# A two-part fp32 feed-forward: hidden activations kept on chip, down products one output block at a time

**Trace summary.** The page is one execution under the profiler, slowest core; times in us unless marked ns, Lnnn a source line. Parts: engine busy times, 40 slices in busy tenths (PEclk is TensorE's granted clock), DMA queues, the critical chain, the costliest instruction groups (busy, mean ns, idle before and its releaser), DMA issues. The chain is left out here.

```text
span 1972.1 us, 34566 instructions
## 1 busy us (share of the span) xinstructions
PE 1951.2 (99%) x12830; PEld 1700.3 (86%) x12830; DVE 1215.8 (62%) x1950; ACT 897.7 (46%) x1435; POOL 223.2 (11%) x234
## 2 busy tenths in 40 slices
PE   9999999999999999999999999999999999999998
PEld 6777888777787788998898999999998999999997
DVE  5554443354443655546666677897668667777665
ACT  5444322244432544435554444764445444655443
POOL 1000100111121001201111001000001000201000
PEclk8999999999999999999999999999999999999999
DMA  7221343411234322343355555455555555445553
GB/s 308 94 73 65 128 160 129 139 65 65 73 105 150 113 95 97 113 144 108 129 171 182 182 187 183 145 174 186 182 187 196 181 184 188 161 159 183 181 184 115
DMA packets 79426, 289.18 MB, mean 147 GB/s; under 512 B 8912, under 2 KB 9168, under 8 KB 79312
## 3 DMA queue, kind: packets, MB, share of 16 engines
q1 hardware_dynamic: 77760, 282.13, 41.9%
q0 software_dynamic: 1120, 4.72, 0.8%
q10 hardware_dynamic: 432, 0.72, 0.1%
HBM read 286.49 MB, written 1.05 MB: 146 GB/s over the span
## 5 line engine op out<-in xcount | busy, mean ns | idle before, releaser
L1990 DVE TENSOR_TENSOR w_lo<-raw,w_hi 128x1024 fp32r<-128x1024 f32 x484 | 597.0, 1239 | 300.4 <-ACT w_hi L1677 298.9
L1677 ACT ACTIVATE w_hi<-raw 128x1024 fp32r<-128x1024 f32 x484 | 507.2, 1054 | 392.4 <-PE bank L2634 237.4
L2640 PE MATMUL bank<-h,w_hi 128*128 128x512 f32 x1376 | 491.0, 399 | 1.0 <-DVE h L2148 0.7
L2632 PE MATMUL bank<-h,w_hi 128*128 128x512 f32 (+1 forms) x1344 | 474.8, 353 | 4.3 <-DVE w_lo L1990 1.5
L2633 PE MATMUL bank<-h,w_hi 128*128 128x512 f32 (+1 forms) x1344 | 453.3, 337 | 0.0
L2634 PE MATMUL bank<-h,w_lo 128*128 128x512 f32 (+1 forms) x1344 | 452.7, 337 | 0.0
L2642 PE MATMUL bank<-h,w_lo 128*128 128x256 f32 x1376 | 386.2, 281 | 0.0
L2640 PEld LDWEIGHTS bank<-h,w_hi 128*128 128x128 f32 x1376 | 258.7, 188 | 61.7 <-DVE h L2148 1.4
L2632 PEld LDWEIGHTS bank<-h,w_hi 128*128 128x128 f32 x1344 | 254.6, 189 | 60.3 <-issue 30.0
L2634 PEld LDWEIGHTS bank<-h,w_lo 128*128 128x128 f32 x1344 | 254.8, 190 | 28.2
L2633 PEld LDWEIGHTS bank<-h,w_hi 128*128 128x128 f32 x1344 | 255.3, 190 | 21.8
(11 more groups left out here) (261 smaller groups left out, 2369.6 us busy)
## 6 DMA issues: line engine op xcount, KB each, us to landing
raw<-in_weights SPq DMA_DIRECT2D x516, 512.0 KB, 3.3
early<-in_first SPq DMA_DIRECT2D x10, 512.0 KB, 13.5
bias<-in_rpb POOLq DMA_DIRECT2D x8, 384.0 KB, 3.3
early_o<-in_first SPq DMA_DIRECT2D x4, 512.0 KB, 16.5
x<-in_tokens SPq DMA_DIRECT2D x3, 512.0 KB, 7.4
work<-in_first SPq DMA_DIRECT2D x2, 512.0 KB, 15.9
out<-cols_out SPq DMA_DIRECT2D x4, 256.0 KB, 2.9
con<-in_consts SPq DMA_DIRECT2D x1, 544.0 KB, 17.9
```

The costliest lines, as they stand in the source:

```text
L1677: nc.scalar.activation(w_hi[:, n % SPLIT, :], raw[:, t % RAW, :], ACT.Copy).then_inc(hi_ready, 1)
L1990: dve.tensor_tensor(w_lo[:, t % RAW, :], raw[:, t % RAW, :], w_hi[:, SPLIT_NO[t] % SPLIT, :].bitcast(F32), ALU.subtract).then_inc(lo_ready, 1)
L2632: nc.tensor.matmul(dst, w_hi[:, SPLIT_NO[t] % SPLIT, at], hi, start=start, stop=False, skip_group_check=shared)
L2640: nc.tensor.matmul(bank[:, :], w_hi[:, SPLIT_NO[t] % SPLIT, at], h[:, k, 0:BOTH], start=k == 0, stop=k == KC - 1, skip_group_check=True)
```

**Old kernel.**

| what | value |
|---|---|
| median of 3 runs | 1974.02 us (1968.16 to 1974.66) |
| the profiled execution: time, span | 1973.84 us, 1972.1 us |
| TensorE (PE) busy, matmuls | 1951.2 us (99%), 12830 |
| VectorE (DVE) busy | 1215.8 us (62%) |
| ScalarE (ACT) busy | 897.7 us (46%) |
| GpSimd (POOL) busy | 223.2 us (11%) |
| mean granted TensorE clock | 0.995 |
| DMA, mean rate | 147 GB/s |

**Computes.**

```python
def swiglu(x, w_in, w_out):
    g, u = jnp.split(x @ w_in, 2, axis=-1)
    return (jax.nn.silu(g) * u) @ w_out

def second_block(x, ...):
    h = x
    for i in range(DEPTH):                       # DEPTH = 2
        h = h + 0.5 * swiglu(rms_norm_2(h, ffn1_norm[i]), ffn1_w_in[i], ffn1_w_out[i])
        ...
        h = h + m                                # a recurrent or a spatial-gating mixer
        h = h + 0.5 * swiglu(rms_norm_2(h, ffn2_norm[i]), ffn2_w_in[i], ffn2_w_out[i])
    return rms_norm_2(h, final_norm)
```

**Change tried.** All gate and up tiles of a feed-forward come first, then its 22 down tiles. The hidden activations of all 22 chunks stay in SBUF, high and low part side by side (`hid`, laid over buffers of the mixers). The down weights are laid out anew on the host: output block 0 with its 22 chunks, then output block 1, and so on, in two alternating banks; each block is added to the residual in two halves when its sum is complete. A down block takes two matmuls (512 and 256 columns) in place of three of 256. Within a tile, the eight high-weight matmuls come first and the eight low-weight ones behind them (the first gate tile of a feed-forward keeps the pairs); the first group waits for the high part of the tile alone. The feed-forward loops of ScalarE and VectorE and the down products of TensorE are written out without a loop. The first scaling of the gate by the norm's row factor moves from VectorE to GpSimd, which already does the second.

```diff
-            def halves(bank, w, k):
-                t, blk = w
-                at = slice(P * blk, P * blk + P)
-                nc.tensor.matmul(bank[:, :], w_hi[:, SPLIT_NO[t] % SPLIT, at], h[:, k, 0:BOTH], ...)
-                return nc.tensor.matmul(bank[:, 0:SEQ], w_lo[:, t % RAW, at], h_hi[:, k, 0:SEQ], ...)
+            def high_half(bank, t, j, both, start, stop):
+                at = slice(P * j, P * j + P)
+                return nc.tensor.matmul(bank[:, :], w_hi[:, SPLIT_NO[t] % SPLIT, at], both, ...)
+            def low_half(bank, t, j, hi, stop):
+                at = slice(P * j, P * j + P)
+                return nc.tensor.matmul(bank[:, 0:SEQ], w_lo[:, t % RAW, at], hi, ...)
...
                     for k in range(KC):
                         if first:
                             pe.wait_ge(h_lo_ready, norm.chunks[k].h + 1)
-                        if in_one(which, i):
-                            ins = three(bank[:, 0:SEQ], (t, k), h_hi[:, k, 0:SEQ], h_low[:, k, :], ...)
-                        else:
-                            ins = halves(bank, (t, k), k)
+                        high_half(bank, t, k, h[:, k, 0:BOTH], k == 0, k == KC - 1)
+                        if first:
+                            ins = low_half(bank, t, k, h_hi[:, k, 0:SEQ], k == KC - 1)
+                    if not first:
+                        pe.wait_ge(lo_ready, base + (SPLIT_NO[t] + 1))
+                        for k in range(KC):
+                            ins = low_half(bank, t, k, h_hi[:, k, 0:SEQ], k == KC - 1)
                     ins.then_inc(tile_used, 1)
...
-                    for dc in dcs:
-                        dst = out_bank[dc // 2][:, SEQ * (dc % 2):SEQ * (dc % 2) + SEQ]
-                        ins = three(dst, (t, dc), hid_hi[:, i % 2, :], hid_lo[:, i % 2, :], ...)
+            def down_step(st):
+                f, t = st.u.n, st.tile
+                blocks = [divmod(KC * st.at + j, FC) for j in range(KC)]
+                pe.wait_ge(hi_ready, SPLIT_NO[t] + 1)
+                for j, (d, i) in enumerate(blocks):
+                    if d == 0:
+                        pe.wait_ge(hid_lo_ready, FC * f + i + 1)
+                    elif i == 0 and d >= 2:
+                        pe.wait_ge(down_added, KC * f + d - 1)
+                    high_half(T[d % 2], t, j, hid[:, i, :], i == 0, i == FC - 1)
+                pe.wait_ge(lo_ready, SPLIT_NO[t] + 1)
+                for j, (d, i) in enumerate(blocks):
+                    ins = low_half(T[d % 2], t, j, hid[:, i, 0:SEQ], i == FC - 1)
+                    if i == FC - 1 and j < KC - 1:
+                        ins.then_inc(down_full, 1)
+                ins.then_inc(tile_used, 1)
...
+            def down_residual_step(st):
...
+                dve.scalar_tensor_tensor(out=v, in0=b[:, SEQ:BOTH], scalar=0.5, in1=v, op0=ALU.mult, op1=ALU.add)\
+                    .then_inc(half_added, 1)
+                dve.wait_ge(half_added, KC * f + d + 1)
+                dve.scalar_tensor_tensor(out=v, in0=b[:, 0:SEQ], scalar=0.5, in1=v, op0=ALU.mult, op1=ALU.add)\
+                    .then_inc(down_added, 1)
...
+                for i in range(2, FC):
+                    up_sum(i)
+                    mult(i)
+                    split(ahead + ffn_tile("u", i) + 1)
+                    if i < FC - 1:
+                        gate_sum(i + 1)
+                        low(i)
+                        split(ahead + ffn_tile("u", i + 1))
```

More of the change, by code:

```diff
@@ L40 @@
 SPLIT = 4
-ROUND = 4
+ROUND = 6
 AHEAD = 3
@@ L97, in tile_order @@
         for f in (0, 1):
[L98 to L101, removed]
+            for i in range(FC):
+                out += [("ffn_g", layer, f, i), ("ffn_u", layer, f, i)]
+            out += [("ffn_o", layer, f, r) for r in range(FC)]
             if f == 0 and layer == 0:
@@ L158, in lay_out_weights @@
         elif kind == "ffn_o":
-            out[t] = a[f"ffn{n + 1}_w_out_2"][layer][P * which[1]:P * which[1] + P]
+            if which[1] == 0:
+                out[t:t + FC] = down_tiles(a[f"ffn{n + 1}_w_out_2"][layer])
         elif kind == "rec_y":
@@ L900, in build_schedule @@
     norm_mean(s, norm)
-    for k in range(KC):
-        s.add("weigh", norm=norm, k=k)
     norm_spread(s, norm)
@@ L915, in schedule_ffn, with down_end @@
     norm.m_spread = s.use("M")
[L916 to L919, removed]
+    ffn = s.add("ffn", t=s.tile, norm=norm, job=s.uses["G"], s_use=s.uses["S"])
+    s.tile += 2 * FC
+    s.split_n += 2 * FC + 1
     after = new_norm(s, SEQ, how, weight, adds)
-    bank_residuals(s, after, ffn)
-    return after
+    ends = {(FC * d + FC - 1) // KC: d for d in range(KC)}
+    for r in range(FC):
+        s.split_ahead(s.tile)
+        s.flush()
+        s.add("down", tile=s.tile, at=r, u=ffn)
+        if r in ends:
+            down_end(s, after, ffn, ends[r], s.tile)
+        s.tile += 1
+    return after
+def down_end(s, after, ffn, d, tile):
+    up = s.add("down_residual", u=ffn, k=d, tile=tile if FC * (d + 1) % KC == 0 else None)
+    if after.how == "h":
+        after.chunks.append(s.add("split_x", norm=after, k=d, up=up, h=s.count("h")))
+    if d % 2:
+        square(s, after, d - 1, 2, up)
+    if after.how == "out":
+        s.add("weigh", norm=after, k=d, up=up)
 def bank_residuals(s, after, u):
@@ L1116, in schedule_spatial @@
     return row_last(s, 1, weight)
-UP_SUMS = FC - 1
+DOWN_FULL = KC - 2
 MIXER_TILES = ("rec_r", "rec_y", "sg_v", "sg_u")
-def in_one(which, i):
-    return which == "u" and i == FC - 1
 def ffn_tile(which, i):
-    if which == "o":
-        return 3 * i + 4 if i < FC - 1 else 3 * FC - 1
-    return (0 if i == 0 else 3 * i - 1) + (which == "u")
+    return 2 * i + (which == "u")
 def block_kernel(nc, weights, first, params, consts, tokens, rpb, gate_a, gate_x, spatial, spatial_b, out):
@@ L1349, in block_kernel @@
         hid_lo_ready = sem("hid_lo_ready")
+        down_full = sem("down_full")
+        half_added = sem("half_added")
+        down_added = sem("down_added")
         bank_full = sem("bank_full")
@@ L1607, in ffn_step, with scale @@
                 pool.wait_ge(m_free, st.norm.m_spread + 1)
-                def scale_silu(i, r=None):
+                def scale(i, r=None):
                     cnt = 0 if r is None else r * ROUND
+                    v = silu_g[:, i % 2, :]
+                    pool.wait_ge(gate_summed, cnt + (FC * f + i + 1))
+                    pool.tensor_tensor(v, v, rstd[:, 0:SEQ], ALU.mult).then_inc(gate_scaled, 1)
                     pool.wait_ge(silu_ready, cnt + (FC * f + i + 1))
-                    v = silu_g[:, i % 2, :]
                     pool.tensor_tensor(v, v, rstd[:, 0:SEQ], ALU.mult).then_inc(silu_scaled, 1)
-                scale_silu(1)
-                with pool.Fori(0, (FC - 2) // ROUND) as r:
+                for i in range(2):
+                    scale(i)
+                with pool.Fori(0, (FC - 4) // ROUND) as r:
                     for i in range(2, ROUND + 2):
-                        scale_silu(i, r)
+                        scale(i, r)
+                for i in range(FC - 2, FC):
+                    scale(i)
                 if f == 2:
@@ L1663, in split_step, with split @@
             def split_step(st):
-                split(st.t, None)
-            def split(t, r):
-                if r is None and t >= NT:
+                split(st.t)
+            def split(t):
+                if t >= NT:
                     return
-                base, landed = (0, 0) if r is None else (r * (3 * ROUND), r * (16 * 3 * ROUND // RAW))
-                act.wait_ge(raw_landed[t % RAW], landed + 16 * (t // RAW + 1))
+                act.wait_ge(raw_landed[t % RAW], 16 * (t // RAW + 1))
                 n = SPLIT_NO[t]
                 if n >= SPLIT:
-                    act.wait_ge(tile_used, base + (SPLIT_TILES[n - SPLIT] + 1))
+                    act.wait_ge(tile_used, SPLIT_TILES[n - SPLIT] + 1)
                 nc.scalar.activation(w_hi[:, n % SPLIT, :], raw[:, t % RAW, :], ACT.Copy).then_inc(hi_ready, 1)
@@ L1876, in ffn_step, with high @@
-                split(t0 + AHEAD, None)
-                split(t0 + AHEAD + 1, None)
-                silu(0)
[L1879 to L1886, removed]
+                def high(i):
+                    act.wait_ge(hid_ready, FC * f + i + 1)
+                    nc.scalar.activation(hid[:, i, 0:SEQ], hidden[:, i % 2, :], ACT.Copy).then_inc(hid_hi_ready, 1)
@@ L1888, in rec_gates_step @@
+                ahead = t0 + AHEAD
+                for t in range(4):
+                    split(ahead + t)
+                silu(0)
+                split(ahead + 4)
+                silu(1)
+                high(0)
+                high(1)
+                for i in range(2, FC):
+                    split(ahead + ffn_tile("u", i))
+                    silu(i)
+                    split(ahead + ffn_tile("u", i) + 1)
+                    high(i)
             def rec_gates_step(st):
@@ L1983, in _, with split @@
```

(150 more changed lines are left out.)

99 lines of the change are left out of this document (24 added, 75 removed).

**Estimate beforehand.** The prediction took TensorE, through the spacing of its matmuls, to bound the kernel. Savings of 9.1 us on down blocks, 5.7 us on up blocks and 0.4 us on closing up tiles made 15 us: 1959 us, range 1951 to 1970 us.

**Outcome.** New time over old: 0.9911, so faster.

| what | before | after |
|---|---|---|
| median | 1974.01 us | 1955.74 us (1953.18 to 1956.2) |
| ratio, 95% interval | | 0.9911 (0.9891 to 0.9932) |
| profiled execution: time, span | 1973.84, 1972.1 us | 1955.3, 1953.6 us |
| TensorE matmuls | 12830 | 12094 |
| VectorE, GpSimd busy | 1215.8, 223.2 us | 1244.9, 340.1 us |

A forecast was written before the change was run, and what follows sets the result against it.

The forecast's parts named there:

- TensorE alone sets the time: Whole kernel: TensorE is busy for 99% of the span, so only its matmul spacing counts and relaxed waits are worth nothing.
- VectorE, feared to stretch a chunk of two tiles by 0.45 us: Gate and up tiles: about 4.7 us of VectorE work per 5.6 us chunk might stretch 88 chunks, costing 40 us; thought unlikely.
- Down blocks, 9.1 us: Down tiles: 0.347 us a block in place of 0.360, saving 704 x 0.013 = 9.1 us.
- Up blocks, 5.7 us, and 0.4 us on four closing up tiles: Up tiles: grouping saves 1376 x 0.004 = 5.7 us against pairs at 0.351 us; closing tiles, formerly in threes, 0.4 us.
- If grouping gave nothing and only the pairs' rate came, some 6 us would be left.: Feed-forward tiles: without a gain from grouping sizes, the pairs' rate alone would leave some 6 us of the saving.
- The end of each feed-forward changes little.: Feed-forward ends: one block's residual in two short steps replaces one bank's, with little change in time.

**Why the prediction was nearly right, and where it missed.**

The main cause of the measured gain is the spacing of TensorE's matmuls in the feed-forwards: 12.8 of the 18.5 us by which the profiled execution became shorter. Down tiles went from 2.88 to 2.79 us (88 tiles, 7.6 us), and the gate and up tiles from the third chunk on from 2.82 to 2.79 us (160 tiles, 5.2 us). Another 4.6 us are stalls of TensorE that the new order took away, which the prediction had put at nothing. That the total came out so near (18.3 against 15 us) is in part luck: the spacing gave 2.4 us less than its sum, and the stalls and the start of the program made up for it.

- **TensorE alone sets the time.** Held inside the tiles. It was said that the change relaxes waits that cost nothing; for the wait for a tile's low part this is so, as a kernel that waits for it ahead of each tile, grouped by two, took 1954.0 us against 1955.7. VectorE, feared to stretch a chunk of two tiles by 0.45 us, held no tile up: the gate and up tiles show 0.5 us of idle time in all. At the ends of the feed-forwards it did not hold (below).
- **Down blocks, 9.1 us.** The mechanism held, with 7.6 measured. The sum took 0.227 + 0.120 us a block, the first figure from matmuls of another stage; the tiles show 0.230 + 0.119. With only the down tiles put back to three matmuls a block, they took 63.36 us a feed-forward instead of 61.46, and the kernel 1959.4 us. About 4.7 of the 7.6 us come with the third matmul alone, at the slower of two paces that pairs have (62.19 us a feed-forward), and 2.9 from grouping.
- **Up blocks, 5.7 us, and 0.4 us on four closing up tiles.** The mechanism held, with 5.2 measured for both (a closing tile is the last up tile of a feed-forward, which had three matmuls a block). Two errors nearly cancel in the 5.7: a pair cost 0.353 us and not the 0.351 read from one tile, and a grouped block 0.349 and not 0.347. Done alone in the kernel before, grouping gave 4.4 us in the median (3.4 in the feed-forwards of its trace), ratio 0.9981 (0.9971 to 0.9991), once a wait that it had lengthened was moved away; before that it gave nothing that can be measured (0.9992, 0.9983 to 1.0002).
- **"If grouping gave nothing and only the pairs' rate came, some 6 us would be left."** This step failed. With pairs in every tile the changed kernel took 1957.5 us, 16 us less than before, ratio 0.9908 (0.9878 to 0.9937), which can't be told from the changed kernel's. Pairs have no single rate: in one execution, at the same granted clock, they ran at 0.353 us a block in three feed-forwards and at 0.347 in the fourth, and the times of the kernel with pairs lay between 1948.2 and 1963.9 us. The kernel before showed the slower pace after its first tiles. Against the slower pace grouping is worth 8.3 us in the traces. Against the quicker one it would lose some 5 us, as an estimate from 0.349 and 0.347 us over 2080 blocks, and the fastest execution with pairs was 5 us faster than the fastest one of the changed kernel (1953.2); its mean clock was higher too (0.999 against 0.997), so that some of this may be the program start. What the traces do show is that grouped tiles hold one pace: 2.79 us in every feed-forward of the five kernels that have them, and the changed kernel's times lie within 3 us of each other (1953.2 to 1956.2).
- **"The end of each feed-forward changes little."** This step failed too. Since the output blocks are finished one after another, TensorE no longer stands for the last chunks of the new activation. At the mixers 80.5 us became 79.4 in both, 2.1 us together. In the first two chunks of the feed-forwards 2.5 us went, of which 1.4 lie in the first tile of the third one (4.26 to 2.83 us) and 1.0 in the first one, where TensorE had stood 0.6 us for the row factor. The new order with all matmuls as before (three a block down, pairs up) took 1965.4 us, ratio 0.9958 (0.9944 to 0.9972), so it went with some 8 us in the median. Its trace shows the same 2.1 us at the mixers and 2.5 us in the first two chunks, so these 4.6 us are the order's. Of the rest, 2.0 us are one feed-forward at the quicker pace, and 1.8 program start and end.
- **The rest** of the profiled difference, 1.3 us, lies ahead of any changed code and goes with the clock granted in the first 50 us (0.93 instead of 0.90). Executions of the kernel before alone range over 1968.2 to 1976.1 us, the faster ones with the higher mean clock (0.998 at 1968.4 us, 0.993 at 1976.1 us).

In the traces a matmul of 512 columns took 0.230 us and one of 256 took 0.119, each with a weight load of its own: 17 and 12 ns above the columns at 2.4 GHz, the level granted there. The Trainium skill, "TensorE: Matmul & The Clock Gate", section "Wait — 56ns, not 53.3ns?", gives a fixed cost of about 2.5 ns a matmul on top of its columns, back to back. By it 704 matmuls fewer would be worth 1.8 us, as an estimate, and their order nothing. The traces disagree: 704 fewer were worth 4.7 us in pairs at the slower pace, and the same pair of sizes cost 0.347, 0.348, 0.349 or 0.353 us.

What decides which of the two paces a feed-forward of pairs takes stays open. The quickest execution with pairs (1948.2 us) was not the one profiled, so that it ran at the quicker pace throughout is an inference from its time.

**What to carry to other kernels.**

Where TensorE is busy throughout, count matmuls and look at the distance between their starts, over many tiles: a few nanoseconds a matmul were nearly 13 us here, and a single tile read from the trace (2.81 us, where the mean was 2.82) misleads. Group matmuls of one size (two in a row did as well as eight) for a pace that stays the same, and check what else sits inside the tile, since a reordered tile reaches an embedded step earlier and may wait there. When a sum is finished block by block, its consumer can start on the first blocks while the last are made; here that took away stalls of 2.1 us at the mixers and 1.4 us at the third feed-forward. Compare stretches and not only spans: the unchanged start of the program alone differed by 6 us between executions.

**What the runs showed of the hardware.**

Alternating matmuls of 512 and 256 columns, each with its own weights, ran at two steady paces, 0.353 and 0.347 us a pair, in the same program and execution at a granted clock of 1.00, and from the third chunk of a feed-forward on kept a pace to its last up tile. Groups of eight ran at 0.349 us a block in the tiles of all four feed-forwards, and groups of two at 0.348. Three matmuls of 256 columns took 0.360 us in the down tiles of every kernel that has them, whatever the order of the work around them. The stretch ahead of the feed-forwards, the same code in eight programs, took 1034.3 us where the first 50 us were granted 1.00 of the clock, 1037.2 to 1038.4 at 0.90 and 1040.5 at 0.83.
